# Combining stage of a product-key expert layer: later first splits and loads, fewer early steps, units fetched by sixteen, rows added in a narrower span

## The edit

Five things. (1) `EARLY` has six entries, not eight, so fewer pieces of the combining stage run inside the hidden stage. (2) The values of step 0 are split after the first gated weights, at the last early entry, and those of step 1 at step 0 of the loop, behind the hidden stage, where before both were split inside it. (3) SyncE's loop loads the values of step `n + 2` at step `n`, where before they were those of `n + 3`, from step 1 on; loads of steps 2 and 3 no longer stand ahead of the loop. Their place against the loads of gates and hidden values, and against the pause at step 58, moves with it; what each load waits for is as before. (4) Rows are added from step 4 to step 59 (steps 3 to 61 before). (5) Units are gathered 16 at a time, in bursts between the rows, where before it was 8. The slots of the fourth tile also move to another place in SBUF.

```diff
-ROWS, UNITS = 8, 8
+ROWS, UNITS = 8, 16
...
-FIRST_ROW = 3
+FIRST_ROW = 4
...
-EARLY = (N_KEYS - 12, N_KEYS - 10, N_KEYS - 8, N_KEYS - 7, N_KEYS - 6, N_KEYS - 5, N_KEYS - 4, N_KEYS - 3)
+EARLY = (N_KEYS - 12, N_KEYS - 10, N_KEYS - 8, N_KEYS - 4, N_KEYS - 3, N_KEYS - 2)
...
 def rows_by(n):
-    steps = STEPS - 2 - FIRST_ROW
+    steps = STEPS - 4 - FIRST_ROW
     return min(HK, max(0, (n + 1 - FIRST_ROW) * HK // steps))
...
-        self.slot_gate = {i: region.tensor(f"slot_gate{i}", [P, HK], F32) for i in range(ADDED)}
-        self.slot_place = {i: region.tensor(f"slot_place{i}", [P, HK], U32) for i in range(ADDED)}
+        slots = (*range(ADDED), DENSE)
+        self.slot_gate = {i: region.tensor(f"slot_gate{i}", [P, HK], F32) for i in slots}
+        self.slot_place = {i: region.tensor(f"slot_place{i}", [P, HK], U32) for i in slots}
...
-        self.slot_gate[DENSE] = region.tensor(f"slot_gate{DENSE}", [P, HK], F32)
-        self.slot_place[DENSE] = region.tensor(f"slot_place{DENSE}", [P, HK], U32)
...
     load_gated(0)
     yield
-    yield
-    load_values(2)
-    yield
     load_gated(1)
-    yield
-    load_values(3)
-    for _ in range(2):
+    for _ in range(3):
         yield
     for n in range(STEPS):
         g, sub = n // 2, n % 2
-        if n and n + 3 < STEPS:
-            load_values(n + 3)
+        if n + 2 < STEPS:
+            load_values(n + 2)
         if sub == 0 and g + 2 < GROUPS:
             load_gated(g + 2)
...
 def combine_tensor(m, keep, p):
     pe, s = m.pe, m.s
-    for _ in EARLY:
+    for _ in range(6):
         yield
...
-    for _ in range(3):
+    for _ in range(4):
         yield
-    split_values(0)
-    yield
-    yield
-    split_values(1)
-    yield
     split_gated(0)
     yield
+    split_values(0)
     yield
 
     act.wait_ge(s.hidden_summed, N_KEYS)
     for n in range(STEPS):
         g, sub = n // 2, n % 2
-        if n and n + 1 < STEPS:
+        if n + 1 < STEPS:
             split_values(n + 1)
...
     for _ in range(3):
         yield
-    split_values(0)
-    yield
-    yield
-    split_values(1)
     gate_hidden(0)
     yield
     split_gated(0)
     yield
+    split_values(0)
     yield
     added = 0
     for n in range(STEPS):
         g, sub = n // 2, n % 2
-        if n and n + 1 < STEPS:
+        if n + 1 < STEPS:
             split_values(n + 1)
```

## The program it belongs to

```python
def peer(xn, wq, subkeys, u, v):
    ...
        c_top, c_idx = lax.top_k(cand, K)
        i1 = jnp.take_along_axis(i_top[:, :, 0], c_idx // K, axis=-1)
        i2 = jnp.take_along_axis(i_top[:, :, 1], c_idx % K, axis=-1)
        e = i1 * N_KEYS + i2
        g = jax.nn.softmax(c_top, axis=-1)
        ue = jnp.take(u, e, axis=0)
        ve = jnp.take(v, e, axis=0)
        act = jax.nn.gelu(jnp.einsum('thkd,td->thk', ue, xb).astype(jnp.float32), approximate=False)
        return jnp.einsum('thk,thkd->td', (g * act).astype(xb.dtype), ve)

def first_block(...):
    ...
        x = x + peer(rmsnorm(x, norm_ffn_g[l]), peer_wq[l], peer_subkeys[l], peer_u[l], peer_v[l])
    return rmsnorm(x, final_norm_g)

def reference(...):
    x = first_block(...)
    return second_block(x, ...)
```

## The kernel as it stood

| | |
|---|---|
| time, median of 3 runs | 2083.84 us (2080.65 to 2086.53) |
| the profiled execution's own time | 2086.53 us |
| its span in the trace | 2085.2 us |
| busy in the span: PE, PEld | 2000.7 us (96%), 1615.7 us (77%) |
| DVE, ACT, POOL | 1233.4 us (59%), 726.1 us (35%), 811.8 us (39%) |
| DMA, mean over the span | 180 GB/s |
| chain that ended last, by engine | PE 84%, DVE 7%, ACT 5%, issue 3%, DMA 1% |

### One profiled run, no edit

One profiled execution on the slowest core, in us unless ns is written; L12 is line 12 of the kernel. 1 busy time (PEld: TensorE's weight loads), 2 busy tenths in 40 slices (PEclk: granted clock), 3 DMA queues, 4 the chain that ended last, 5 costly groups with the idle time before them and its releaser, 6 DMA issues.

```text
span 2085.2 us, 23686 instructions
## 1 busy us (share of the span) xinstructions
PE 2000.7 (96%) x9123; PEld 1615.7 (77%) x9123; DVE 1233.4 (59%) x2196; ACT 726.1 (35%) x1031; POOL 811.8 (39%) x535
## 2 busy tenths in 40 slices
PE   6989999999999999999999999999999879998999
PEld 5777778888888766888888888888888667676677
DVE  4355442399999542222223688888888756776534
ACT  4334542333333333222223333333333344344531
POOL 0000000005878888887401868776876000000000
PEclk9999999999999999999999999999999989999999
DMA  6433232146666657866655899999999422221032
GB/s 212 163 121 112 92 136 95 66 132 161 143 151 140 133 108 196 227 148 143 175 188 206 312 371 361 361 376 366 351 358 390 167 59 63 71 81 41 21 109 83
DMA packets 175233, 374.91 MB, mean 180 GB/s; under 512 B 56593, under 2 KB 89873, under 8 KB 163601
## 3 DMA queue, kind: packets, MB, share of 16 engines
q1 hardware_dynamic: 109248, 277.03, 39.1%
q0 software_dynamic: 61696, 84.12, 15.0%
q10 hardware_dynamic: 4176, 12.26, 1.5%
HBM read 312.38 MB, written 60.95 MB: 179 GB/s over the span
## 4 chain that ended last, share of the span: by engine, by line
PE 84%; DVE 7%; ACT 5%; issue 3%; DMA 1%; ACTq 0%; SPq 0%; DVEq 0%
PE bank L1475 31%; PE bank L306 16%; PE bank L307 16%; PE bank L308 16%; DMA weights_raw<-in_w_in 1%; PE bank L2036 1%; DVE u_low L1526 1%; DVE hot_part L1422 1%; DVE weights_low L299 1%; PE bank L1090 1%; ACT weights_high L290 1%; PE bank L489 1%; PE bank L2062 0%; PE bank L2082 0%; DVE mix_small L812 0%
## 5 line engine op out<-in xcount | busy, mean ns | idle before, releaser
L1338 POOL DMA_INDIRECT gates_scratch<-slot_gate,slot_place x256 | 437.0, 1707 | 302.5 <-DVE slot_place L1306 208.4
L1475 PE MATMUL bank<-xn_low,u_high 128*128 128x512 f32 x1024 | 409.8, 400 | 0.0
L1475 PE MATMUL bank<-xn_high,u_low 128*128 128x512 f32 x1024 | 399.3, 390 | 0.0
L1475 PE MATMUL bank<-xn_high,u_high 128*128 128x512 f32 x1024 | 398.6, 389 | 0.0
L1526 DVE TENSOR_TENSOR u_low<-u_raw,u_high 128x1024 fp32r<-128x1024 f32 x128 | 156.3, 1222 | 311.3 <-ACT u_high L1497 280.7
L306 PE MATMUL bank<-v_high,w_high 128*128 128x512 f32 x768 | 300.1, 391 | 9.0 <-DVE v_low L1730 9.0
L307 PE MATMUL bank<-v_low,w_high 128*128 128x512 f32 x768 | 299.7, 390 | 0.0
L308 PE MATMUL bank<-v_high,w_low 128*128 128x512 f32 x768 | 299.7, 390 | 0.0
L299 DVE TENSOR_TENSOR weights_low<-weights_raw,weights_high 128x1024 fp32r<-128x1024 f32 (+1 forms) x105 | 127.4, 1217 | 232.2 <-ACT weights_high L290 231.9
L1621 POOL DMA_INDIRECT row_unit<-units_scratch,slot_place x128 | 171.3, 1338 | 158.8 <-DMA units_scratch<-hidden 120.1
L1475 PEld LDWEIGHTS bank<-xn_high,u_high 128*128 128x128 f32 x1024 | 192.2, 188 | 40.6
(11 more groups left out here) (341 smaller groups left out, 3055.8 us busy)
## 6 DMA issues: line engine op xcount, KB each, us to landing
u_raw<-in_peer_u SPq DMA_DIRECT2D x128, 512.0 KB
v_raw<-in_peer_v SPq DMA_DIRECT2D x64, 1024.0 KB
weights_raw<-in_w_in SPq DMA_DIRECT2D x64, 512.0 KB, 3.7
hidden_scratch<-hidden SPq DMA_DIRECT2D x128, 192.0 KB
hidden_in<-hidden_scratch SPq DMA_DIRECT2D x32, 768.0 KB
gates_scratch<-nothing POOLq DMA_DIRECT2D x16, 1024.0 KB, 4.1
gate_in<-gates_scratch SPq DMA_DIRECT2D x32, 512.0 KB
weights_raw<-in_w_out SPq DMA_DIRECT2D x16, 512.0 KB, 3.7
```

What stands on the lines that cost most here:

```text
L1338: pool.engine.indirect_dma_start(gates, bass.IndirectOffsetOnAxis(p.slot_place[t][:, i:i + 1], 0), p.slot_gate[t][:, i:i + 1], None, compu ...
L1475: step = pe.engine.matmul(m.bank[b][:, :], left[:, k, :], right[:, k, :], start=(done == 0), stop=(done == 3 * KT - 1))
```

## Measured

Change in run time: +1.1%.

The changed kernel takes 2108.05 us (median of 4 runs, 2105.31 to 2109.3) against 2084.45 us: a ratio of 1.0113, 95% interval 1.0096 to 1.0132. It is slower, by 23.6 us. The profiled execution, the slowest of the changed kernel's (2112.32 us), has a span of 2111.0 us, 25.8 us more than before.

The account below looks back on a forecast made before the run. The prediction took TensorE's combining products, gapless at full clock from 1134 to 1640 us, as the bound. It summed -2 us (tail) and +3 us (one stall) to +1 us, giving 2085 us, range 2076 to 2098 us.

Parts of the forecast that it names:

- where a wait would show: Combining stage, 1134 to 1640 us: TensorE runs without a gap, so reordering counts only where v_low comes too late.
- the first stall: Combining stage, row 8 there at about 1205 us, wanted at about 1200: about 3 us of TensorE stall, once.
- later bursts should just fit: Bursts after the first: 16 rows in seven steps, 57 us, against 53 us of GpSimd work, so no further stall.
- strongest rival: Each of seven later bursts empties eight row buffers, stalling TensorE 2 us: 2098 us; no own chance, slower by over 0.3% 0.24.
- a gain of 2 us: Tail, the 9.0 us wait before a step at 1649 us: weights asked for about 5 us sooner, 2 us off.
- the moved splits: Splits moved behind the hidden stage: 2.3 us of v_low fit inside the 8.16 us step.

## Review

### Why the prediction of no change was wrong, and where it was right

**The main cause.** The changed kernel is slower by 23.6 us because GpSimd issues the gathers of 16 units (one unit is one hidden value for each token) in one uninterrupted burst, during which it can issue no gather of a row that VectorE adds. With the units gathered 8 at a time again and all else as changed, the kernel took 2084.69 us, a ratio of 1.0000 to the kernel before. With 16 at a time as the only change in the kernel before it took 2101.66 us (ratio 1.0086), and with the 16 spread between the rows in the changed kernel 2081.65 us (ratio 0.9989). VectorE adds the rows in program order ahead of the v_low of the next step, so a late row becomes a late v_low (the low part of the values, which the matmuls need), and TensorE waits. It waited for v_low 28.0 us in 13 waits, where it had waited 9.0 us in one. Eight of them, 15.6 us together, stand in the one or two steps behind each of six of the seven later bursts; four, 4.4 us, come after 1535 us, where ScalarE had waited for late values; the last, 8.0 us, answers to the 9.0 of the kernel before.

**Right: where a wait would show, and the first one.** The prediction said that only a late v_low can cost time in this stage. It put row 8 at 1205 us and the first stall behind it, near 1208. The trace has the row added at 1205.79 us after a wait of 7.73 us, and TensorE's wait of 3.55 us ends at 1209.33. (It took a unit as 1.56 us, where eight from 1182.33 to 1195.12 us make 1.60; its 26 us for 16 units are right even so.)

**Wrong, the step that failed: "later bursts should just fit".** It compared sums: 53 us of GpSimd's work for 16 units and 16 rows against 57 us in which VectorE needs 16 rows. But the rows come through eight buffers, and what decides is the longest stretch without one. In the second of the seven later bursts the last row ahead of it was issued at 1234.03 us, the next at 1263.84, and VectorE could use that one at 1268.35, 4.5 us after its issue. That is 34.3 us between one row's issue and the next row's arrival. At 16 rows in 57 us VectorE wants 9.6 rows in such a stretch, and it has eight, enough for 28.5 us. The prediction's own numbers gave 26 us of burst and about 3 us up to the landing, 29 us and so already more than that; the burst was 27.6 us (1236.24 to 1263.84), the landing at most 4.5. So the stall came not once but again at later bursts: VectorE waited for a row six times, 27.0 us in all. The prediction named this as its strongest rival, at 2098 us; it should have had the greater chance.

**Mis-sized: the price of a stall.** The rival was priced at 2 us for each of seven bursts. The first two cost TensorE 3.55 and 3.48 us of waiting, and behind them it ran at a granted clock of 0.59 and 0.57 for some microseconds, near the 1.2 GHz level: from 1272 to 1279 us it started 19 matmuls, where 31 fit at the 0.2266 us of the full clock, so another 2.7 us. Of the 25.8 us between the two profiled spans, 19.0 are waits for v_low. The other 6.8 fit the slow matmuls: between 1134 and 1640 us 38 matmuls started about 0.4 us behind the one before them, none of them in the kernel before, which makes some 6.8 us more than at full clock. Most of them (9, 13 and 8) followed the waits of 3.55, 3.48 and 1.94 us; after one of 2.01 us there was only one. With the slow matmuls behind them the 15.6 us of waits at the bursts come to about 22 us, or 3.7 us for each of six bursts (an estimate from these figures).

**The tail: a gain of 2 us was forecast, and none came.** The prediction took 2 us off the tail because SyncE asks for the weights of the second block sooner. It overlooked that the values of step 61, the last but two, now stand behind those weights: in the changed kernel they landed 14.4 us after their issue, the wait ahead of step 62 was 8.0 us, against 9.0, and a new one of 1.2 us stood ahead of step 61. With units by 8 in the changed kernel the wait ahead of step 62 was 5.3 us, so there the gain came (3.7 us), but 5.1 us of short waits earlier in the stage used it up. The new order alone, in the kernel before, cost 13 us by the medians (2095.36 us, ratio 1.0050), with waits of 5.75 us ahead of step 61 and 5.71 us ahead of step 62. With the new row schedule beside it the kernel took 2083.04 us (ratio 1.0004). So the new order costs time only with the old row schedule, in which rows reach into the tail. How it comes about is in part argued: with the order alone GpSimd's queue moved 2.95 MB of rows from 1613 to 1635 us while the weights and these values were on their way; with the rows finished by step 59 it moved 0.20 MB from 1610 to 1632 us, and the values landed 10.9 us after their issue, not 16. The Trainium skill, in "DMA: Bandwidth & Descriptors", section "Issuing engines are not separate DMA queues", says that transfers started by the scalar, sync and gpsimd engines run on the same 16 DMA engines and interleave; this trace agrees, as the loads of SyncE's queue became quicker when GpSimd's queue fell silent. But the rows are not all of it: in the changed kernel GpSimd's queue moved only 0.16 MB from 1635 to 1656 us, and with the units spread 0.07 MB from 1607 to 1627 us, and the values still took 14.4 and 13.1 us. What sets the time between 10.9 and 14.4 us stays open.

**Right: the moved splits cost nothing.** The kernel before with order and row schedule changed, and its early splits kept, and the changed kernel with units by 8, which has the late splits, both measure as the kernel before (1.0004 and 1.0000).

The parts don't add up. The order alone cost 13 us and the bursts alone 19.5 us (2101.66 against 2082.18 us; by the ratios about 10 and 18), which would make more than the 23.6 us measured, and taking the new order out of the changed kernel gained nothing in the median (2107.23 us, ratio 1.0113). One reason can be read: in the changed kernel the last row was issued at 1630.59 us, 10 us before the values of step 61 were asked for, and its waits in the tail are about as long as before (1.2 and 8.0 us against 9.0). That a late value also hides behind a late row, since VectorE waits for both in one program, is likely and not shown.

### What to carry to other kernels

Where one in-order engine feeds two streams, compare the longest gap in the stream with the tighter buffer (the burst's length plus the landing time of the transfer behind it) with buffers times the consumer's pace; the share of busy time and the work in a period do not tell it. Enlarge a batch by spreading its pieces between the other stream's, not by a longer burst. And when a queue's order is changed, list what now stands behind the moved transfer, and what the other queues carry in the same microseconds.

### What was not expected of the hardware

Landing times varied much with what else was under way: one row of 512 KB took 4.5 us from issue to use while the DMA engines were 0.86 busy on average, and a load of 1 MB in the tail took 16 us while rows were gathered and 10.9, 13.1 or 14.4 us in kernels where the rows were all but over. SyncE itself was held longer by issuing the two weight chunks beside the rows, 9.6 us against 4.5 us, although the profile shows no semaphore that it waited for there.

A pause well under 3.5 us can slow TensorE too: behind one of 1.94 us eight matmuls started about 0.43 us apart instead of 0.23.
